# Routing in a mixture-of-experts step: the two best experts by VectorE's eight-largest and index instructions, and the first selection matrix in one compare

### What is the reference?

```python
def rms_norm(x, g):
    xf = x.astype(F32)
    y = xf * lax.rsqrt(jnp.mean(xf * xf, axis=-1, keepdims=True) + EPS)
    return (y * g.astype(F32)).astype(x.dtype)
...
def routed_experts(xt, eidx, gate, w_gate, w_up, w_down):
    ...
    def expert_block(args):
        xblk, e = args
        hid = jax.nn.silu(xblk @ w_gate[e]) * (xblk @ w_up[e])
        return hid @ w_down[e]
    ...
    return jnp.einsum('tkd,tk->td', ys[dest_orig].reshape(T, TOP_K, D), gate.astype(ys.dtype))

def hier_moe(xn, w_rg, b_rg, w_re, b_re, w_gate, w_up, w_down):
    B, L, D = xn.shape
    T = B * L
    xt = xn.reshape(T, D)
    p_g = jax.nn.softmax((xt @ w_rg).astype(F32) + b_rg.astype(F32), axis=-1)
    g_sel = jnp.argmax(p_g, axis=-1)
    pg_sel = jnp.max(p_g, axis=-1, keepdims=True)
    e_logits = ((xt @ w_re).astype(F32) + b_re.astype(F32)).reshape(T, N_GROUPS, EXP_PER_GROUP)
    e_in = e_logits[jnp.arange(T), g_sel]
    top_p, top_i = lax.top_k(jax.nn.softmax(e_in, axis=-1), TOP_K)
    gate = pg_sel * top_p / jnp.sum(top_p, axis=-1, keepdims=True)
    eidx = (g_sel[:, None] * EXP_PER_GROUP + top_i).astype(jnp.int32)
    return routed_experts(xt, eidx, gate, w_gate, w_up, w_down).reshape(B, L, D)

# layer 0: gated DeltaNet, then hier_moe; layer 1: differential attention, then hier_moe;
# for one prompt of 256 tokens and 8 samples of 4 tokens with the same weights
h = h + o
h = h + hier_moe(rms_norm(h, norm_m[layer]), w_rg[layer], b_rg[layer], w_re[layer], b_re[layer],
                 w_gate_e[layer], w_up_e[layer], w_down_e[layer])
```

### Which lines change?

The chosen group is masked with one instruction less: the compare yields 1 for the groups not chosen, and one instruction multiplies by -FAR and adds the logits. In place of two rounds of maximum, compare, multiply, maximum and compare, VectorE's `max` gives the eight largest of a token's 32 masked logits for each tile, `max_index` their places, and two compares with the expert numbers (a new constant) make the one-hot rows. The rank takes three matmuls in place of four, the second with the first tile's counts broadcast over two tiles. The six compares that build `sel0` become one over 384 columns.

```diff
--- before.py
+++ after.py
@@ -66,6 +66,7 @@
     c["lanes"] = np.tile(64 * (p // 64) + p % 4 * 16 + p % 64 // 4, (128, 1))
     c["eps"] = np.full((128, 1), EPS)
     c["falling"] = np.tile(N_EXPERTS - np.arange(N_EXPERTS), (128, 1))
+    c["expert_no"] = np.tile(np.arange(N_EXPERTS), (128, 1))
     c["odd"] = np.tile(np.arange(N_EXPERTS) % 2, (128, 1))
     tok = p[:, None] + 128 * np.arange(TOK_TILES)[None, :]
     c["token_no"] = np.stack([np.stack([tok, TOP_K * tok + k], 1) for k in range(TOP_K)], 1) - NOWHERE
@@ -1966,8 +1967,8 @@
         gbest = sb("gbest", [128, NT])
         masked = sb("masked", [128, NT, N_EXPERTS])
         etmp = sb("etmp", [128, NT, N_EXPERTS])
-        ebest = sb("ebest", [128, NT])
-        top = sb("top", [128, TOP_K, NT])
+        top8 = sb("top8", [128, NT, 8])
+        index8 = sb("index8", [128, NT, 8], U32)
         oneh = sb("oneh", [128, TOP_K, NT, N_EXPERTS])
         both = sb("both", [128, NT, N_EXPERTS])
         ktmp = sb("ktmp", [128, TOP_K, NT, N_EXPERTS])
@@ -2323,22 +2324,22 @@
             link(V.tensor_tensor(gpick[:], lg, bc(gmax[:], N_GROUPS), ALU.is_equal))
             link(V.tensor_tensor(gpick[:], gpick[:], over_tiles(m["falling"][:, 0:N_GROUPS], N_GROUPS), ALU.mult))
             link(V.tensor_reduce(gbest[:], gpick[:], AX.X, ALU.max))
-            link(V.tensor_tensor(gpick[:], gpick[:], bc(gbest[:], N_GROUPS), ALU.is_equal))
-            link(V.tensor_scalar(gpick[:], gpick[:], 1.0, FAR, ALU.subtract, ALU.mult))
-            link(V.tensor_tensor(masked[:].rearrange("p t (g e) -> p t g e", g=N_GROUPS), le.rearrange("p t (g e) -> p t g e", g=N_GROUPS),
-                                 gpick[:].unsqueeze(3).broadcast_to([128, NT, N_GROUPS, EXP_PER_GROUP]), ALU.add))
+            link(V.tensor_tensor(gpick[:], gpick[:], bc(gbest[:], N_GROUPS), ALU.not_equal))
+            link(V.scalar_tensor_tensor(masked[:].rearrange("p t (g e) -> p t g e", g=N_GROUPS), gpick[:].unsqueeze(3).broadcast_to([128, NT, N_GROUPS, EXP_PER_GROUP]), -FAR,
+                                        le.rearrange("p t (g e) -> p t g e", g=N_GROUPS), ALU.mult, ALU.add))
+            for t in range(NT):
+                last = V.max(top8[:, t, :], masked[:, t, :])
+            link(last)
+            for t in range(NT):
+                last = V.max_index(index8[:, t, :], top8[:, t, :], masked[:, t, :])
+            link(last)
             for k in range(TOP_K):
-                link(V.tensor_reduce(top[:, k, :], masked[:], AX.X, ALU.max))
-                link(V.tensor_tensor(etmp[:], masked[:], bc(top[:, k, :], N_EXPERTS), ALU.is_equal))
-                link(V.tensor_tensor(etmp[:], etmp[:], over_tiles(m["falling"][:, 0:N_EXPERTS], N_EXPERTS), ALU.mult))
-                link(V.tensor_reduce(ebest[:], etmp[:], AX.X, ALU.max))
-                link(V.tensor_tensor(oneh[:, k], etmp[:], bc(ebest[:], N_EXPERTS), ALU.is_equal))
-                if k == 0:
-                    link(V.scalar_tensor_tensor(masked[:], oneh[:, k], -3.0 * FAR, masked[:], ALU.mult, ALU.add))
+                last = V.tensor_tensor(oneh[:, k], bc(index8[:, :, k], N_EXPERTS), over_tiles(m["expert_no"][:, :], N_EXPERTS), ALU.is_equal)
+            link(last)
             V.tensor_tensor(both[:], oneh[:, 0], oneh[:, 1], ALU.add).then_inc(s["hots"], 1)
 
             V.tensor_tensor(gexp[:], lg, bc(gmax[:], N_GROUPS), ALU.subtract).then_inc(s["gdiff"], 1)
-            V.tensor_tensor(ratio[:], top[:, 1, :], top[:, 0, :], ALU.subtract).then_inc(s["tdiff"], 1)
+            V.tensor_tensor(ratio[:], top8[:, :, 1], top8[:, :, 0], ALU.subtract).then_inc(s["tdiff"], 1)
             link(V.tensor_reduce(colhot[:], oneh[:].rearrange("p k a (g e) -> p (k a) g e", e=2), AX.X, ALU.add))
             for k in range(TOP_K):
                 for j in range(2):
@@ -2346,10 +2347,8 @@
 
             dve.wait_ge(s["ranked"], 1)
             link(V.scalar_tensor_tensor(pos0[:], ps_rank[:, :, 0:2], BELOW, both[:, :, 0:2], ALU.add, ALU.mult))
-            for t in range(NT):
-                for e in range(2):
-                    last = V.tensor_scalar(sel0[:, t, SLOTS * e:SLOTS * e + SLOTS], low, pos0[:, t, e:e + 1], None, ALU.is_equal)
-            last.then_inc(s["sel0_made"], 1)
+            V.tensor_tensor(sel0.rearrange("p t (e r) -> p t e r", e=2), low.unsqueeze(1).unsqueeze(1).broadcast_to([128, NT, 2, SLOTS]),
+                            pos0[:].unsqueeze(3).broadcast_to([128, NT, 2, SLOTS]), ALU.is_equal).then_inc(s["sel0_made"], 1)
             link(V.scalar_tensor_tensor(etmp[:], ps_rank, float(SLOTS), over_tiles(m["odd"][:, :], N_EXPERTS), ALU.is_ge, ALU.add))
             link(V.scalar_tensor_tensor(lane[:], etmp[:], float(SLOTS), ps_rank, ALU.mult, ALU.add))
             link(V.tensor_tensor(ktmp[:], oneh[:], lane[:].unsqueeze(1).broadcast_to([128, TOP_K, NT, N_EXPERTS]), ALU.mult))
@@ -2559,8 +2558,7 @@
             keep_busy(26)
             pe.wait_ge(s["hots"], 1)
             T.matmul(ps_rank, m["before"][:, :], both[:], start=True, stop=False)
-            T.matmul(ps_rank[:, 1, :], ones[:, :], both[:, 0, :], start=False, stop=False)
-            T.matmul(ps_rank[:, 2, :], ones[:, :], both[:, 0, :], start=False, stop=False)
+            T.matmul(ps_rank[:, 1:3, :], ones[:, :], both[:, 0:1, :].broadcast_to([128, 2, N_EXPERTS]), start=False, stop=False)
             T.matmul(ps_rank[:, 2, :], ones[:, :], both[:, 1, :], start=False, stop=True).then_inc(s["ranked"], 1)
             for t in range(NT):
                 T.matmul(ps_count, ones[0:rows[t], :], both[0:rows[t], t, :], start=(t == 0), stop=(t == NT - 1))
```

### Where does the old version spend its time?

One profiled execution on the slowest core, in us unless ns is written; L12 is line 12 of the kernel. 1 busy time (PEld: TensorE's weight loads), 2 busy tenths in 40 slices (PEclk: granted clock), 3 DMA queues, 4 the chain that ended last, 5 costly groups with the idle time before them and its releaser, 6 DMA issues. The chain is left out here.

```text
span 1503.3 us, 20267 instructions
## 1 busy us (share of the span) xinstructions
PE 1466.4 (98%) x7687; PEld 734.1 (49%) x7687; DVE 634.0 (42%) x1658; ACT 286.9 (19%) x754; POOL 75.4 (5%) x124
## 2 busy tenths in 40 slices
PE   9999999999999999999999999899999999999997
PEld 8787878767333333333334445557333333333332
DVE  3666567546323423433344144744342343333424
ACT  2424343314100110101001003524011010100102
POOL 0101010101000000000000000001000000000000
PEclk9999999999999999999999999999999999999999
DMA  7432323468999999999999035795999999999995
GB/s 227 146 117 76 117 76 121 174 238 316 424 428 430 428 431 431 431 429 426 425 427 410 31 144 210 268 373 195 412 430 428 432 429 430 431 431 426 427 426 240
DMA packets 101793, 484.54 MB, mean 322 GB/s; under 512 B 16443, under 2 KB 51167, under 8 KB 67923
## 3 DMA queue, kind: packets, MB, share of 16 engines
q1 hardware_dynamic: 97058, 478.77, 78.4%
q0 software_dynamic: 4320, 4.42, 0.8%
q10 hardware_dynamic: 336, 0.27, 0.1%
HBM read 483.77 MB, written 10.97 MB: 329 GB/s over the span
## 5 line engine op out<-in xcount | busy, mean ns | idle before, releaser
L2593 PE MATMUL moe_ps_gate<-slots,moe_xrT 128*64 128x512 f32 x1024 | 228.6, 596 | 1.0 <-DMA slots<-in_w_gate_e_dram 1.0
L2593 PE MATMUL moe_ps_up<-slots,moe_xrT 128*64 128x512 f32 x1024 | 226.8, 595 | 2.1 <-DMA slots<-in_w_up_e_dram 2.1
L2620 PE MATMUL moe_ps_y<-slots,router_inputs 128*64 128x512 f32 x960 | 212.6, 596 | 0.0
L2593 PEld LDWEIGHTS moe_ps_up<-slots,moe_xrT 128*64 128x64 f32 x1024 | 72.0, 137 | 152.5 <-issue 140.4
L967 PE MATMUL gdn_bank<-gdn_xT,slots 128*128 128x288 f32 x512 | 136.4, 410 | 0.7 <-ACT slots L486 0.7
L2593 PEld LDWEIGHTS moe_ps_gate<-slots,moe_xrT 128*64 128x64 f32 x1024 | 70.4, 137 | 130.7 <-issue 129.5
L2455 DVE TENSOR_TENSOR resid<-resid,moe_ps_x 128x512 f32<-128x512 f32 x60 | 41.3, 688 | 216.2 <-PE moe_ps_x L2636 216.2
L2620 PEld LDWEIGHTS moe_ps_y<-slots,router_inputs 128*64 128x64 f32 x960 | 66.2, 137 | 125.0 <-issue 124.7
L2424 DVE TENSOR_TENSOR router_inputs<-router_inputs,moe_ps_up 128x512 f32<-128x512 f32 x32 | 22.0, 688 | 225.0 <-PE moe_ps_up L2593 225.0
L2229 ACT ACTIVATE moe_xrT<-moe_ps_x,router_inputs 128x128 f32<-128x128 f32 x128 | 36.5, 368 | 364.1 <-PE moe_ps_x L2574 348.5
L967 PEld LDWEIGHTS gdn_bank<-gdn_xT,slots 128*128 128x128 f32 x512 | 92.6, 190 | 22.7 <-issue 1.1
(11 more groups left out here) (515 smaller groups left out, 1816.4 us busy)
## 6 DMA issues: line engine op xcount, KB each, us to landing
slots<-in_w_gate_e_dram SPq DMA_DIRECT2D x40, 2048.0 KB, 22.9
slots<-in_w_up_e_dram SPq DMA_DIRECT2D x40, 2048.0 KB, 22.7
slots<-in_w_down_e_dram SPq DMA_DIRECT2D x40, 2048.0 KB, 25.2
slots<-in_w_gate_e_dram SPq DMA_DIRECT2D x48, 1024.0 KB, 26.2
slots<-in_w_up_e_dram SPq DMA_DIRECT2D x48, 1024.0 KB, 26.7
slots<-in_w_down_e_dram SPq DMA_DIRECT2D x48, 1024.0 KB, 26.3
slots<-in_w_in_a_dram SPq DMA_DIRECT2D x16, 1024.0 KB, 5.7
slots<-in_w_kv_dram SPq DMA_DIRECT2D x4, 2048.0 KB, 18.4
```

What stands on the lines that cost most here:

```text
L2593: last = T.matmul(ps[64 * e:64 * e + 64, :], xgT[:, k, 64 * e:64 * e + 64], slots[:, slot[2 * n + e], 512 * k:512 * k + 512], start=(k == ...
L2620: last = T.matmul(ps_y[64 * e:64 * e + 64, h, :], hidT[:, k, 64 * e:64 * e + 64], slots[:, slot[4 + e], 1024 * k + 512 * h:1024 * k + 512 ...
```

### How long did it take before?

| What | Value |
|---|---|
| Time, median of 3 runs | 1507.09 us (1506.17 to 1508.59) |
| Profiled execution, span | 1503.3 us |
| TensorE (PE) busy | 1466.4 us, 98% of the span |
| VectorE (DVE) busy | 634.0 us, 42% |
| ScalarE (ACT) busy | 286.9 us, 19% |
| GpSimd (POOL) busy | 75.4 us, 5% |
| HBM traffic | 484.54 MB, mean 322 GB/s |
| TensorE busy from 1200 to 1440 us (second mixture of experts) | 240.00 us, granted clock 1.00 |
| DMA engines in the same stretch | busy share 1.01, 429 GB/s |

### What was predicted before the run?

TensorE's path through filler, ranking and selection product, then the unbroken matmuls and weight stream, was taken to bound the kernel. Saving 0.2 and 0.5 us a layer, 1.4 us for two, took 1507.09 to 1505.7 us, range 1503.9 to 1507.7.

### Faster or slower?

New time over old: 1.0048, so close to no change.

The kernel became slower: 1513.75 us (1510.54 to 1516.9, 6 runs) against 1506.1 us of before (1502.77 to 1508.59, 6 runs), ratio 1.0048, 95% interval 1.0037 to 1.006. That is 7.65 us more by the medians; the profiled executions, 1512.0 us after and 1503.3 us before, stand 8.7 us apart.

The account below looks back on a forecast made before the run.

Parts of the forecast that it names:

- The first part is hidden: Second-layer routing on VectorE: the new search for the two best experts fits beside TensorE's 6.07 us filler, so gains nothing.
- The rival forecast of 1513 us: Routing: six max and index instructions at about 1 us outlast the filler by 3.5 us a layer; slower over 0.2%: 4%.
- The second part is paid out, 0.7 us a layer: After the filler: one ranking matmul less saves 0.2 us, one compare of 384 columns for six saves 0.5 us.
- It reaches the end, since behind the product the matmuls and the weight stream follow without a pause: Behind the selection product: TensorE and DMA engines are full, so the 1.4 us saved over two layers shortens the whole time.

### Why was the prediction wrong?

The forecast was 1505.7 us (1503.9 to 1507.7), 1.4 us below before, with a chance of 4% for slower by over 0.2%. Measured were 1513.75 us, 0.48% slower.

**Main cause.** The change adds a constant of 32 float32 columns to the table that lies in SBUF, the chip's own memory, ahead of the ten weight slots, and so moves the slots from byte 34304 of each partition, a multiple of 256, to byte 34432, which leaves 128 over. The transfers of expert weights into them then bring 427 GB/s where they brought 430, in the middle of both streams, and 420 where they brought 426, late in the second, with the DMA engines as full as before (1.01). Each of the two expert stretches, which end on those transfers, grows by over 4 us (450.5 to 454.7 us, and 460.8 to 465.4 us from the selection product to the end). With the slots, and the tiles laid behind them, moved by 128 bytes and nothing else changed, the kernel before took 1514.56 us, ratio 1.0056 (1.0037 to 1.0076); moved by 256 bytes it took 1506.86 us, ratio 0.9996 (0.9984 to 1.0009). The rates account for the lengths: 60 pieces of 2 MB at 427 in place of 430 GB/s and 24 at 420 in place of 426 take about 3.7 us more a stream, an estimate from these rows, against the 4.1 and 4.6 us measured.

**"The first part is hidden": right.** The shorter search was forecast to gain nothing, because TensorE meanwhile runs its 26 filler matmuls to the end. It was done 1.90 us sooner after the filler's start (3.88 against 5.78 us), and the ranking still began 5.91 us after it, when the filler ended. The rival forecast of 1513 us, by which the maximum and index instructions take about 1 us each and outlast the filler, comes near the measured time, but not by its mechanism: one MAX8 over 32 columns took 182 ns, one FIND_INDEX8 185 ns with 79 ns for loading its values.

**"The second part is paid out, 0.7 us a layer": right.** Behind the filler, one ranking matmul less gave 0.2 us and one compare of 384 columns took 0.56 us (forecast 0.55) for six that took 1.07 us; from filler to selection product it was 7.60 in place of 8.36 us in both layers, 0.76 us each.

**"It reaches the end, since behind the product the matmuls and the weight stream follow without a pause": the step that failed.** A stream that follows without a pause passes on an earlier start only if it stays as long as it was, and that was taken for granted: the prediction names no cost of the new constant, and so put at nothing, without a reason, what 128 bytes ahead of every weight slot do to the streams. The forecast saving itself came out: with the whole change and the slots at byte 34304 again, by cutting the constant `falling` to the 4 columns still read, the kernel took 1505.06 us against 1506.79 us of before, ratio 0.9988 (0.9978 to 0.9999), just under the forecast. The term that was missing from the sum: two expert stretches longer by 4.1 and 4.6 us and the first mixer by 1.5 us. Less the 1.5 us saved, these are the 8.7 us between the spans.

**The rivals.** The new routing instructions aren't to blame: the new constant alone, unused, with the old routing, took 1517.68 us (ratio 1.005 to 1.0092). Nor is the longer table in HBM needed, since the slots moved by 128 bytes slowed the kernel with the old table. That it adds something isn't excluded: the constant alone took 3.1 us more than the move alone, with overlapping intervals.

**What stays open.** The Trainium skill (DMA: Bandwidth & Descriptors, How a descriptor splits into AXI transactions) states of reads that a transfer is cut into pieces of up to 256 bytes, each from a multiple of 256, so that one that starts elsewhere begins with a piece whose unused bytes still cost beats of 32 bytes. By that rule, carried over to the writing side, a row that starts 128 past a boundary costs 128 bytes more, an estimate of 0.8% for 16 KB and 1.6% for 8 KB. The traces' 0.7% and 1.4%, with the shifted start at the writing side, and the return to the full rate at 256 agree with it. That halving the row doubles the loss fits a cost by the row rather than by the byte. Whether the loss arises in the DMA engines or at SBUF no run here shows, nor what a remainder other than 128 costs. In the runs with moved slots the tiles behind the slots moved as well; that the loss lies in the transfers is read from their rate. Of the first mixer's 1.1 to 1.8 us the traces show where TensorE loses most: in three places it waits 1.1 to 1.7 us in all for VectorE's `gdn_TU` (L1071 after) in the three kernels with 128 over, and at most 0.4 us in the others. What made VectorE late there stays open.

### What carries over to other kernels?

Where transfers bound the kernel, a change to what lies ahead of their target in SBUF is a change to the transfers: a small tile or constant laid ahead of big buffers moves them all, and a gain of 1.5 us was buried under a loss that measured 7.8 and 10.9 us in the two runs that had it alone. So round the start of streamed buffers up to 256 bytes rather than 32, or keep what lies ahead of them at its size; and when GB/s fall at the same DMA share, compare the addresses before the instructions. With a start that can't be moved, long rows lose less (0.7% at 16 KB, 1.4% at 8 KB). A shorter search that ran beside 6.07 us of filler gained nothing, because the count of the filler stayed.

### What did the runs show of the hardware?

A start 128 bytes past a multiple of 256 cost the streams 0.7% of their rate at rows of 16 KB (430 to 427 GB/s) and 1.4% at rows of 8 KB (426 to 420 GB/s), and the kernel before 0.56% of its time; 256 bytes cost nothing that 10 runs show (1506.86 against 1506.79 us). This is small, but the two expert stretches that stream make up 61% of the span (450.5 and 460.8 of 1503.3 us).

Finding the eight largest of 32 columns and their places cost little for 128 rows: three tiles took 0.38 us for all MAX8, and 0.59 us from the first value load (1041.50) to the end of the last FIND_INDEX8 (1042.09).
